# HGRN's levels, state and norm moved to earlier slots of a decoder trunk

**Trace summary.** One profiled execution on the slowest core, in us unless ns is written; L12 is line 12 of the kernel. 1 busy time (PEld: TensorE's weight loads), 2 busy tenths in 40 slices (PEclk: granted clock), 3 DMA queues, 4 the chain that ended last, 5 costly groups with the idle time before them and its releaser, 6 DMA issues.

```text
span 318.5 us, 3802 instructions; the slowest of 8 cores (314.7 to 318.6 us)
## 1 busy us (share of the span) xinstructions
PE 274.3 (86%) x1244; PEld 158.5 (50%) x1244; DVE 109.1 (34%) x149; ACT 115.9 (36%) x171; POOL 53.3 (17%) x65
## 2 busy tenths in 40 slices
PE   0399999999998989999793999998769999996763
PEld 0386758858774336786572776336223333331110
DVE  0596798458666812100405800331231000000002
ACT  2781679940117226440599005942011111100001
POOL 2147521115114106132030000220000000000000
PEclk9999999999999999999998799999796999998998
DMA  6999989029406999940000979999999999999981
GB/s 147 322 352 333 334 237 302 25 90 266 173 0 164 308 338 339 337 169 0 0 2 0 337 256 250 333 324 346 335 356 286 319 344 353 331 335 302 340 323 42
DMA packets 21763, 77.61 MB, mean 244 GB/s; under 512 B 2672, under 2 KB 2928, under 8 KB 21744
## 3 DMA queue, kind: packets, MB, share of 16 engines
q1 hardware_dynamic: 21744, 77.37, 75.1%
HBM read 77.10 MB, written 0.26 MB: 243 GB/s over the span
## 4 chain that ended last, share of the span: by engine, by line
PE 59%; DMA 12%; ACT 10%; SPq 8%; issue 5%; DVE 5%; DVEq 0%; ACTq 0%
PE pown L1107 19%; PE pacc L1084 9%; PE pacc L1086 9%; PE pacc L1085 9%; SPq L359 7%; DMA raw<-in_wu 6%; DMA arena<-in_wu 6%; PE pown L1142 2%; ACT whi L501 2%; PE pown L1097 1%; PE pside L1232 1%; PE pacc L1208 1%; PE pacc L1219 1%; PE pside L1179 1%; PE pside L1160 1%
## 5 line engine op out<-in xcount | busy, mean ns | idle before, releaser
L1084 PE MATMUL pacc<-hhi,whi 128*128 128x512 f32 x96 | 39.5, 412 | 14.3 <-DVE wlo L783 14.3
L1086 PE MATMUL pacc<-hhi,wlo 128*128 128x512 f32 x96 | 38.0, 395 | 0.0
L1085 PE MATMUL pacc<-hlo,whi 128*128 128x512 f32 x96 | 37.9, 395 | 0.0
L1084 PE MATMUL pacc<-whi,hhi 128*128 128x512 f32 x64 | 26.7, 418 | 2.1 <-DVE arena L830 2.1
L1084 PEld LDWEIGHTS pacc<-hhi,whi 128*128 128x128 f32 x96 | 18.4, 192 | 19.8 <-issue 16.3
L390 POOL TENSOR_TENSOR wlo<-raw,whi 128x1024 fp32r<-128x1024 f32 x8 | 19.5, 2435 | 47.2 <-ACT whi L501 47.2
L783 DVE TENSOR_TENSOR wlo<-raw,whi 128x1024 fp32r<-128x1024 f32 x10 | 14.8, 1478 | 33.3 <-ACT whi L501 33.3
L1086 PE MATMUL pacc<-whi,hlo 128*128 128x512 f32 x64 | 25.9, 405 | 0.0
L1085 PE MATMUL pacc<-wlo,hhi 128*128 128x512 f32 x64 | 25.9, 405 | 0.0
L1051 DVE TENSOR_TENSOR arena<-pacc,gains 128x512 f32<-128x512 f32 x1 | 0.7, 692 | 67.4 <-ACT arena L759 67.4
L501 ACT ACTIVATE whi<-raw 128x1024 fp32r<-128x1024 f32 x18 | 18.9, 1053 | 11.5 <-DMA raw<-in_wu 9.2
(11 more groups left out here) (213 smaller groups left out, 393.0 us busy)
## 6 DMA issues: line engine op xcount, KB each, us to landing
raw<-in_wu SPq DMA_DIRECT2D x76, 512.0 KB, 14.1
arena<-in_wu SPq DMA_DIRECT2D x35, 512.0 KB, 18.2
late<-in_wu SPq DMA_DIRECT2D x28, 512.0 KB, 17.6
arena<-in_xt SPq DMA_DIRECT2D x4, 512.0 KB, 10.2
gains<-in_gains SPq DMA_DIRECT2D x1, 768.0 KB, 14.7
arena<-in_rgw SPq DMA_DIRECT2D x1, 512.0 KB, 12.6
gates<-in_wu SPq DMA_DIRECT2D x1, 512.0 KB, 19.0
x_tok<-in_xo SPq DMA_DIRECT2D x1, 256.0 KB, 12.0
```

What stands on the lines that cost most here:

```text
L1084: mm(pacc[:, j], left[0], right[0], start=(k == 0), stop=False)
L1085: mm(pacc[:, j], left[0], right[1], start=False, stop=False)
L1086: last = mm(pacc[:, j], left[1], right[0], start=False, stop=(k == KT - 1))
```

**Timings so far.**

- median of 3 runs: 322.36 us (322.04 to 323.76)
- profiled execution, its own time: 321.05 us
- span of its slowest core: 318.6 us (core 4)
- TensorE busy, share of the span: 274.3 us, 86%
- ScalarE, VectorE, GpSimd busy: 115.9, 109.1, 53.3 us
- DMA moved: 77.61 MB, mean 244 GB/s
- mean granted TensorE clock, core 4: 0.965

**Task.**

```python
h = rms_norm(x, ln_gains[l, 0])
proj = h @ w_in[l]            # rg_x, sb_q/k/v, hg_q/f/i/g (512 wide each), gate_a/b/c (1024 wide each)
y_a = rg_lru(causal_depthwise_conv(rg_x, ...), ...)
y_b = stick_breaking_attention(sb_q, sb_k, sb_v)
y_c = hgrn2_branch(hg_q, hg_f, hg_i, hg_g, lower_bounds[l], hgrn_norm[l])
merged = sigmoid(gate_a) * (y_a @ w_branch[l, 0]) + sigmoid(gate_b) * (y_b @ w_branch[l, 1]) \
       + sigmoid(gate_c) * (y_c @ w_branch[l, 2])
x = x + rms_norm(merged @ w_out[l], ln_gains[l, 1])
...
x = x + rms_norm(square(relu(rms_norm(x, ln_gains[l, 2]) @ w_up[l])) @ w_down[l], ln_gains[l, 3])

# inside hgrn2_branch, per chunk of 64 tokens
attn = einsum('bhtk,bhtsk,bhsk->bhts', qc, decay, kc)     # decay = exp(b_t - b_s), causal
o = einsum('bhts,bhsv->bhtv', attn, vc) + einsum('bhtk,bhkv->bhtv', qc * exp(b), state)
...
o = o * rsqrt(mean(o * o) + EPS) * norm_gain
o = o * silu(g_raw)
```

**Modification.** Seven assignments of work to slots move, the norm of HGRN's output becomes a function that ScalarE calls earlier in its slot, and the copies of the transposed keys are called from the slot loop. In slot numbers:

| work | before | after |
|---|---|---|
| levels 0 to 6 | 11, 12, 12, 13, 13, 14, 14 | 9, 10, 11, 12, 13, 14, 15 |
| transposes of the decayed keys (4 heads) | 19, 19, 20, 20 | 16, 16, 17, 17 |
| state and output products | 21 | 18 |
| norm of the output | 22 (copy and squares), 23 | 19 |
| transposes of the output | 24 | 20 |
| product with g (`y_own`) and its SiLU | 24 | 23 |
| unit that is first to land in HGRN's buffers | 57 | 53 |

```diff
-S_LEVEL = [S_I + 1, S_I + 2, S_I + 2, S_I + 3, S_I + 3, S_SQ, S_SQ]
-S_KD = [S_K, S_K, S_K + 1, S_K + 1]
+S_LEVEL = [S_GATE[0], S_I, S_I + 1, S_I + 2, S_I + 3, S_SQ, S_GATE[1]]
+S_KD = [S_G, S_G, S_G + 1, S_G + 1]
...
-S_KV = S_K + 2
-S_ON = S_V
-S_YC = S_V + 1
+S_KV = S_GATE[3]
+S_ON = S_KV + 1
+S_OC = S_KV + 2
+S_YC = S_V
...
-             zip((SLOTS[S_YC][2], SLOTS[S_V + 4][2], U_BR[1], U_OUT), JOINS, (*JOINS[1:], N_PLACES))}
+             zip((SLOTS[S_OC][2], SLOTS[S_V + 4][2], U_BR[1], U_OUT), JOINS, (*JOINS[1:], N_PLACES))}
...
+            def output_norm():
+
+                act.wait_ge(o_done, 1)
+                mark(a_.activation(o_sb[0:OWN, :], pside[0:OWN, :], ACT.Copy), o_read)
+                after()
+                for h in range(4):
+                    scratch = lev_q[h // 2][0:OWN, P * (h % 2):P * (h % 2) + P]
+                    step(a_.activation(scratch, o_sb[0:OWN, h * P:(h + 1) * P], ACT.Square,
+                                       accum_out=hg_ss[0:OWN, h:h + 1]))
+                after()
+                tables(SQRT_SET)
+                mark(a_.activation(hg_ss[0:OWN], hg_ss[0:OWN], ACT.Sqrt, bias=epsb[0:OWN], scale=1.0 / P), on_a)
...
                 mark(a_.activation(rg_a[:, j], pown[:, 1], ACT.Sigmoid, bias=c_ba[:, j:j + 1]), rg_sig)
-                copy_kd(S_GATES[j], 0)
...
+                if s == S_ON:
+                    output_norm()
+                copy_kd(s, 0)
                 if s in S_GATES:
                     recurrence_gate(S_GATES.index(s))
...
                 for F in split_units(s):
                     split_hi(F)
+                copy_kd(s, 1)
...
-                if s == S_KV + 1:
-                    act.wait_ge(o_done, 1)
-                    mark(a_.activation(o_sb[0:OWN, :], pside[0:OWN, :], ACT.Copy), o_read)
-                    after()
-                    for h in range(4):
...
-                if s == S_ON:
-                    tables(SQRT_SET)
-                    mark(a_.activation(hg_ss[0:OWN], hg_ss[0:OWN], ACT.Sqrt, bias=epsb[0:OWN], scale=1.0 / P), on_a)
...
                     mark(a_.activation(rg_u[:, j], pown[:, 1], ACT.Sigmoid, bias=c_bx[:, j:j + 1]), rg_sig)
-                    copy_kd(s, 1)
...
-                    if s == S_YC:
+                    if s == S_OC:
                         transposes_o()
```

**Predicted.** TensorE was taken to bound the kernel up to V's end, the weight stream after it. Minus 8.2 (norm), plus 8 (level 0), minus 1 (late levels) gave about 1 us gained: 321.3 us, range 318.3 to 325.3.

**After the run.** Run time stayed within half a per cent, up by 0.45%.

| | before | after |
|---|---|---|
| median of 20 runs | 322.61 us | 324.53 us |
| ratio, 95% interval | | 1.0045 [1.0028, 1.0062] |
| profiled execution, its own time | 321.05 us | 322.16 us |
| spans of the 8 cores there | 314.7 to 318.6 us | 316.8 to 319.6 us |
| V's end there, mean of 8 cores | 190.0 us | 191.4 us |

Some runs were disturbed on one die or both and are left out of the ratio; 0.45% of 322.61 us is 1.45 us. The interval lies above 1 throughout: the change is a little slower. V's end is read as the moment at which the loading queue issues unit 66, the first that needs it. From there to the end of the span it takes 127.0 us before and 127.3 us after: the difference arises ahead of it.

A forecast was written before the change was run, and what follows sets the result against it.

The forecast's parts named there:

- the sign: Whole kernel: about 1 us faster; chances 0.36 faster, 0.37 same, 0.27 slower.
- What bounds the kernel: TensorE sets the pace up to V's end; then the weight queue streams nearly at its limit, DMA share 0.94 over 127.3 us.
- Earlier landing places bring nothing: Weight loading: earlier places alone bring little; units 53 to 65 come sooner, unit 66 still waits for V.
- Products moved into gate b are neutral: Transposes, state products (3.73 us) and output products move from K to gate b: neutral unless ScalarE's copies wait long.
- The feared 325 us: In K: a transposes' copy behind the second tile's splitting stalls state products; K starts 3 us or more late: 325 us.
- The gain of 8.2 us: In V: moving the norm into K removes TensorE's 5.47 us wait and 2.7 us of slow matmuls.
- The loss of about 8 us: Level 0 behind gate a's first half: TensorE waits 5.8 us, then slow matmuls cost another 2 to 3 us.
- Smaller waits for late levels go, about 1 us: Late HGRN levels: TensorE's smaller waits for them disappear, saving about 1 us.
- The sum: Whole kernel: minus 8.2, plus 8, minus 1, about 1 us gained; 321.3 us, range 318.3 to 325.3.

**Why the prediction had the mechanism and missed the sign.**

**The main cause.** The change loses nearly 9 us by moving HGRN's seven levels; the rest of it, mainly the norm of HGRN's output moved ahead, whose wait of 5.5 us is gone, gains about 7 us. Most of that loss comes because level 0 stands directly behind gate a's first half in TensorE's order, while its inputs are still being made by VectorE and GpSimd: TensorE waited 6.15 us there. The kernel before with only the levels moved took 331.22 us against 322.54 us; the change with only the levels put back in their old slots took 315.73 us. Level 0 is the one that costs: on another chip, with level 0 alone left at its new place, cores 0 to 3 had a median span of 318.25 us, with level 6 alone left at its new place 311.15 us, and in the kernel before 318.95 us. The change as a whole measured 1.0045 [1.0028, 1.0062], +1.45 us.

**What bounds the kernel: held.** The prediction counted only the moment at which V, the last projection that is computed for all tokens, ends, since the stream of weights behind it is full. V's end moved from 190.0 to 191.4 us (mean of 8 cores), the end of the span from 317.0 to 318.7 us; with the levels put back they moved to 182.3 and 310.1 us. The two move together to within 0.8 us.

**Earlier landing places bring nothing: held.** With the levels put back the kernel took 315.73 us with the landing places in HGRN's buffers joining at weight unit 53 and 315.70 us at unit 57. In the change the loading queue waited 13.2 us instead of 38.3 us for the output's transposes, and 18.3 us instead of 11.2 us for V's end.

**Products moved into gate b are neutral: held as far as it was tried.** In the change TensorE waited at most 0.3 us for the copies ahead of the state products, on one core. The kernel before with the norm alone moved was 3.0 us slower than the change with its levels put back, but a wait at V's first tile that came with it (3.99 us instead of 2.1 us) and some eight slow matmuls behind it account for that. The feared 325 us from copies behind K's weights did not come about; with the levels put back the wait for the copies was up to 1.4 us, on cores other than the slowest, and up to 2.7 us in other test kernels. The change's 324.53 us lies near that figure by chance, for another cause.

**The gain of 8.2 us: this step failed by its size.** It was the wait for the normed output (5.47 us) with the slow matmuls behind it (2.7 us) as the slowest core of before showed them. Over all cores that wait was 5.4 to 5.5 us on five and 3.8 to 3.9 us on three; the gain, with the levels put back, measured 6.8 us. The prediction also had no term for V's first tile, where a wait of 2.1 us stays. In the profiled execution after the change eight matmuls behind it started 0.43 us apart instead of 0.23 us, some 1.6 us in all, on four of the eight cores, the slowest among them; on the slowest core before they did not.

**The loss of about 8 us: near, but what was to come off it failed.** The prediction had level 0 wait behind gate a, with slow matmuls after it. The wait was 6.15 us (5.8 expected), on all eight cores. The slow matmuls behind it took 1.4 us on the slowest core of the change, 1.4 to 2.7 us over its cores, and 2.5 us on the slowest core of the kernel before with only the levels moved (2 to 3 expected). On the slowest core of the change the granted clock between 77 and 84 us was 0.74; before it was 1.00 there. The Trainium skill, TensorE: Matmul & The Clock Gate, section "Wait — 56ns, not 53.3ns?", has matmuls of 512 columns start 426.7 ns apart at 1.2 GHz and 215.7 ns at 2.4 GHz; the trace shows 0.43 us and 0.23 us, the second a little longer.

**"Smaller waits for late levels go, about 1 us": this step failed.** The wait of that size before, 0.99 us for a level in slot 14, did go; one of 1.62 us came for level 6 behind gate a's second half. So nothing came off the levels' cost: they cost 8.7 us where the prediction had 8 - 1 = 7 us. How much of the difference is level 6's stays open: with level 6 alone left late, the time showed no cost of it. The path of level 6's wait, in VectorE's, GpSimd's and TensorE's timeline of the change:

```profile
105.03 0.43 DVE L904 TENSOR_TENSOR lev_q<-own_b 128x256 f32<-128x256 f32 x1
...
109.40 3.88 DVE L904 TENSOR_TENSOR lev_q<-own_b 128x256 f32<-128x256 f32 x1
```

```profile
109.02 3.98 POOL L462 TENSOR_TENSOR arena<-arena 128x1792 f32<-128x1792 f32 x1 [1.26 <-ACT arena L685]
114.09 0.56 POOL L443 TENSOR_TENSOR lev_k<-own_k,lev_q 128x128 f32<-128x128 f32 x1 [1.10 <-ACT lev_q L613]
```

```profile
115.01 0.45 PE L1163 MATMUL pside<-lev_q,lev_k 128*64 128x32 f32 x5 [1.62 <-POOL lev_k L443]
```

GpSimd's product of the decayed keys started 0.38 us ahead of level 6's first step on VectorE, and the step that took 0.43 us for level 5 took 3.88 us: the two ended within 0.3 us of each other.

**The sum.** Predicted: -8.2 + 8 - 1, about -1 us, 321.3 us in a range of 318.3 to 325.3. Measured: -6.8 from the rest of the change and +8.7 from the levels make +1.9 by the two kernels that part it, +1.45 in the change itself. With terms of 7 to 9 us that nearly cancel, errors of 1.4 us in the gain and 1.7 us in the levels' cost, both the same way, turned the sign.

**What to carry to other kernels.**

Before a step is moved ahead in an engine's fixed order, look up when its last input is ready in the trace before, and put the step behind that moment: here level 0's inputs came at 77.1 us and the new place was reached at 71.3 us, both readable in one timeline. Try the parts of a rearrangement apart: here one line put back turned +1.45 us into -6.8 us. A gain that is read from one core should be looked up on all of them.

**What the runs showed of the hardware.**

Two instructions of VectorE that ran into a long one of GpSimd ended only 0.3 us behind it. After the change 0.43 us became 3.88 us beside GpSimd's 3.98 us. Before the change the same product met another operation, of another kind. VectorE's timeline of before, around GpSimd's product from 101.99 to 105.97 us:

```profile
101.48 0.45 DVE L856 COPY_PREDICATED attn_t<-masks,pside 64x128 f32<-64x128 int8 x1 [0.35 <-PE pside L1160]
102.87 0.45 DVE L856 COPY_PREDICATED attn_t<-masks,pside 64x128 f32<-64x128 int8 x1 [0.94 <-PE pside L1160]
103.43 2.83 DVE L835 TENSOR_SCALAR arena<-arena,par 128x512 f32<-128x512 f32 x1
...
108.94 0.55 DVE L835 TENSOR_SCALAR arena<-arena,par 128x512 f32<-128x512 f32 x1
```

2.83 us instead of 0.55 us, on a path that nothing waited for. Not every operation is held up: the predicated copy, whose data come from PSUM, took 0.45 us beside the product and 0.45 us ahead of it. The Trainium skill, SBUF — State Buffer, section "Who interferes with whom", says that the two engines share a pair of ports as an exclusive lock: a GpSimd operation and a VectorE operation in a mode that uses both of its ports (it names tensor_scalar among those that can enter one), or with two inputs in SBUF when GpSimd's reads SBUF, block each other fully, whoever comes second. By that rule both delays end with GpSimd's product, and the traces agree (113.3 us against 113.0 us, 106.3 us against 106.0 us); no run here shows in which mode the tensor_scalar ran.

A wait of 2.1 us at V's first tile was followed by matmuls at 0.43 us on the slowest core after the change, but not on the slowest core before it, nor on that of the change with its levels put back; over all cores this was so on four of eight, three of eight and one of eight. The three cores with the shorter wait for the norm before (1, 3 and 7) are the ones whose granted clock, 0.88 between 154 and 168 us against 1.00 on the others, had fallen ahead of it. On all eight cores the transposes of the output start 13.9 us after V's first tile, when ScalarE's and VectorE's chain is done, so the 1.6 us that the clock took on those three made the wait shorter by as much and was hidden.
